# PEER encoder block on one core: four u products ahead of the sweep, dots earlier, and half of the one-hot rows of j on ScalarE

## The diff under test

PE: the u products of the first four pairs (`hid`) are issued within groups 2 and 3, at the places of HID_AT, and in the sweep PE stays four pairs ahead (AHEAD) instead of two; the key transfers follow. The G products move to the two PSUM banks 2 and 3, so that banks 4 to 7 are free for `hid`. ACT: for every second group of four tokens the one-hot rows of j are made on ACT (`spread_j`), as relu(1 - |j - iota|), and no longer on DVE; the `diag` of a step comes ahead of its `g_copy`. DVE: the second `top_experts` and the first dots of group 0 come ahead of residual 2 and 3 and their norms; no pick is left in group 0, and group 1 has one in each step. The buffer of tile 3's norm is laid out as four quarters. Some waits and the orders of QUERIES and PICKS are adapted.

```diff
@@ -48,11 +48,13 @@
 GB_ROWS = 8
 HALF = P // 2
 XH = 3
+AHEAD = 4
+HID_AT = [(2, 5), (2, 13), (3, 4), (3, 10)]
 SWEEP_FROM = (XH + 1) * TOPK
-PICKS = [(2, 0), (2, 1), (1, 0), (2, 2), (1, 1), (2, 3), (1, 2), (2, 4), (1, 3), (2, 5), (1, 4), (2, 6), (1, 5), (2, 7),
+PICKS = [(2, 0), (2, 1), (1, 0), (1, 1), (2, 2), (2, 3), (1, 2), (2, 4), (1, 3), (2, 5), (1, 4), (2, 6), (1, 5), (2, 7),
          (1, 6), (1, 7)]
-QUERIES = [("c", 0), ("c", 1), ("c", 2)] + [("ab", j) for j in range(4)] + [("c", 3)] \
-    + [("ab", j) for j in range(4, PH)] + [("c", j) for j in range(4, PH)] + [("d", j) for j in range(PH)]
+QUERIES = [("c", 0), ("c", 1), ("ab", 0), ("ab", 1), ("c", 2), ("ab", 2), ("ab", 3), ("ab", 4), ("c", 3)] \
+    + [("ab", j) for j in range(5, PH)] + [("c", j) for j in range(4, PH)] + [("d", j) for j in range(PH)]
 
 CONSTS = ["ident", "tri_f", "tri_b", "strict_f", "strict_b", "incl_f", "incl_b"]
 CONSTS += [f"off_{d}{l}" for d in "fb" for l in range(LEVELS)]
...
@@ -958,7 +960,8 @@
         UR = [R2[:, D * j:D * (j + 1)] for j in range(UN)]
         VR = [R2[:, D * (UN + j):D * (UN + j + 1)] for j in range(VN)]
         UD, VD = ([R2[:, a + 2048 * r:a + 2048 * (r + 1)] for r in range(2)] for a in (8192, 12288))
-        N2 = [R1B[:, 0:D], UD[0][:, 0:D], UD[0][:, D:2 * D], MIXT.rearrange("p k s -> p (k s)")[:, 2048:3072]]
+        N2 = [R1B[:, 0:D], UD[0][:, 0:D], UD[0][:, D:2 * D], MIXT[:, 0:4, 2 * P:4 * P]]
+        quarters = lambda ap: ap.rearrange("p (k n) -> p k n", k=4)
         DEC = UD[0]
         LN2B = VD[1][:, 0:D]
         OI, OJ = ([VD[1][:, a + 512 * r:a + 512 * (r + 1)].rearrange("p (t n) -> p t n", n=NK) for r in range(2)]
...
-        mixt = MIXT.rearrange("p k s -> p (k s)")
-        N2TD = mixt[:, 0:2048].rearrange("p (k n) -> p k n", k=KD)
-        GELD = [mixt[:, 3072 + 512 * r:3584 + 512 * r] for r in range(2)]
-        DG = [mixt[:, 3072 + P * r:3072 + P * (r + 1)] for r in range(DN)]
+        N2TD = MIXT[:, :, 0:2 * P]
...
@@ -1060,19 +1062,22 @@
             for half in range(2):
                 sp.wait_ge(sem("g_copy"), 16 * (half + 1))
                 sp.dma_start(g_dram[:, half], GA[:, half]).then_inc(sem(f"g_out{half}"), 16)
+                keys_u(2 + half)
             for half in range(2):
                 sp.wait_ge(*since(f"g_out{half}", 16))
             sp.wait_ge(sem("scores"), len(QUERIES))
             spilled(0)
             spilled(1)
+            keys_u(4)
+            keys_u(5)
             sp.wait_ge(sem("g_mm"), 64)
             keys_v(0)
             keys_v(1)
             sp.wait_ge(sem("h_mm"), 1)
             sp.dma_start(FINB, final_norm_w.partition_broadcast(P)).then_inc(sem("finb_in"), 16)
             for n in range(PAIRS):
-                if n + 2 < PAIRS:
-                    keys_u(n + 2)
+                if 6 <= n + AHEAD < PAIRS:
+                    keys_u(n + AHEAD)
                 if n >= 2:
                     keys_v(n)
...
@@ -1178,6 +1183,19 @@
                     act.wait_ge(sem("v_sum"), r + 1 - DN)
                 act_(DG[r % DN], ident, ACT.Copy, "diag", scale=WGT[g % 2][:, s:s + 1])
 
+            def spread_j(q):
+
+                t = DENSE[1] if q < 32 else DENSE[0]
+                if q % 32 == 1:
+                    act.wait_ge(*since("picked_t", 1 if q < 32 else 2))
+                if q >= 2:
+                    act.wait_ge(sem("g_mm"), q - 1)
+                for k in range(4):
+                    c = JP + 4 * (q % 32) + k
+                    nc.scalar.activation(OJ[1][:, k, :], iota_keys, ACT.Abs, scale=-1.0, bias=PICKT[t][:, c:c + 1])
+                act.drain()
+                act_(OJ[1], OJ[1], ACT.Relu, "oj", scale=-1.0, bias=1.0)
+
             def g_copy(q):
 
                 act.wait_ge(sem("g_mm"), q + 1)
@@ -1185,14 +1203,16 @@
                 if q in (32, 48):
                     act.wait_ge(*since(f"g_out{half}", 16))
                 act_(GA[:, half, :, c:c + 4].rearrange("p i t -> p t i"),
-                     PS[:, 6 + q % 2, :].rearrange("p (t i) -> p t i", t=4), ACT.Copy, "g_copy")
+                     PS[:, 2 + q % 2, :].rearrange("p (t i) -> p t i", t=4), ACT.Copy, "g_copy")
 
             def pair(n):
 
                 act.wait_ge(*since("hid_mm", n + 1))
+                if n == 0:
+                    act.wait_ge(sem("v_sum"), TOPK * XH)
                 if n >= 2:
                     act.wait_ge(*since("wd", 2 * (n - 1)))
-                act_(GELD[n % 2], PS[:, 4 + n % 4, :], ACT.Gelu, "geld")
+                act_(GELD[n % 2], PS[:, 4 + n % 4, :].rearrange("p (i n) -> p i n", i=2), ACT.Gelu, "geld")
 
             def finish(k, src, t):
 
...
@@ -1216,32 +1236,40 @@
             normed(2)
             queries(2)
             scores(2)
+            queries(3)
+            scores(3)
+            gates(1)
+            gelu(0)
             act.wait_ge(sem("out_mm"), T)
             rms(3)
             root(3)
-            for n in range(3, 8):
-                queries(n)
-                scores(n)
-            queries(8)
-            gates(1)
-            gelu(0)
             for g in range(1, 2 * PH + 1):
                 for s in range(TOPK):
                     if g == 1:
-                        scores(8 + s)
-                        if s == 7:
-                            normed(3)
-                        if s < TOPK - 1:
-                            queries(9 + s)
-                        if s == 12:
+                        if 1 <= s < 12:
+                            scores(3 + s)
+                        if s < 12:
+                            queries(4 + s)
+                        else:
+                            scores(2 * s - 9)
+                            if s == 12:
+                                normed(3)
+                            queries(2 * s - 8)
+                            scores(2 * s - 8)
+                            queries(2 * s - 7)
+                        if s == 15:
                             picked_gates(2)
-                    if (g, s) == (2, 0):
-                        picked_gates(1)
+                    if g == 2:
+                        if s == 0:
+                            scores(len(QUERIES) - 1)
+                        if s == 3:
+                            picked_gates(1)
+                    if g <= XH:
+                        diag(g - 1, s)
                     if 2 <= g < 4:
+                        spread_j(2 * (TOPK * (g - 2) + s) + 1)
                         g_copy(2 * (TOPK * (g - 2) + s))
                         g_copy(2 * (TOPK * (g - 2) + s) + 1)
-                    if g <= XH:
-                        diag(g - 1, s)
                     if s == 8 and g + 1 < 2 * PH:
                         gates(g + 1)
...
-                    v.tensor_scalar(OI[q % 2][:, k, :], iota_keys, PICKT[t][:, IP + c:IP + c + 1],
-                                    PICKT[t][:, GP + c:GP + c + 1], ALU.is_equal, ALU.mult)
-                c = JP + 4 * (q % 32)
-                v.tensor_tensor(OJ[q % 2], over_rows(iota_keys, 4), over_cols(PICKT[t][:, c:c + 4], NK), ALU.is_equal) \
-                    .then_inc(sem("oi"), 1)
+                    ins = v.tensor_scalar(OI[q % 2][:, k, :], iota_keys, PICKT[t][:, IP + c:IP + c + 1],
+                                          PICKT[t][:, GP + c:GP + c + 1], ALU.is_equal, ALU.mult)
+                if q % 2 == 0:
+                    c = JP + 4 * (q % 32)
+                    ins = v.tensor_tensor(OJ[0], over_rows(iota_keys, 4), over_cols(PICKT[t][:, c:c + 4], NK), ALU.is_equal)
+                ins.then_inc(sem("oi"), 1)
 
             def dot(g, s):
                 r = TOPK * g + s
                 dve.wait_ge(sem(f"u_row{s % UN}"), 16 * (r // UN + 1))
-                v.tensor_tensor_reduce(out=UR[s % UN], in0=UR[s % UN], in1=N2[tile_of(g)], scale=1.0, scalar=0.0,
+                u = quarters(UR[s % UN]) if tile_of(g) == 3 else UR[s % UN]
+                v.tensor_tensor_reduce(out=u, in0=u, in1=N2[tile_of(g)], scale=1.0, scalar=0.0,
                                        op0=ALU.mult, op1=ALU.add, accum_out=HID[g % 2][:, s:s + 1]) \
                     .then_inc(sem("u_dot"), 1)
...
@@ -1495,43 +1527,41 @@
             top_experts(0)
             residual(1)
             rms(1)
-            residual(2)
-            rms(2)
-            normed(1)
-            normed(2)
-            residual(3)
-            rms(3)
-            normed(3)
+            top_experts(1)
             for g in range(2 * PH + 1):
                 for s in range(TOPK):
+                    if (g, s) == (0, 2):
+                        residual(2)
+                        rms(2)
+                    if (g, s) == (0, 4):
+                        normed(1)
+                        normed(2)
+                    if (g, s) == (1, 3):
+                        residual(3)
+                        rms(3)
+                    if (g, s) == (1, 6):
+                        normed(3)
                     if g < 2 * PH:
                         dot(g, s)
```

(107 more changed lines are left out.)

## What the kernel has to compute

```python
q = (xt @ w_q).reshape(T, 8, 2, 128)
scores = einsum('thpd,hpnd->thpn', q, sub_keys)
s_top, i_top = lax.top_k(scores, 16)
cand = s_top[:, :, 0, :, None] + s_top[:, :, 1, None, :]      # 16 x 16 sums
f_s, f_i = lax.top_k(cand.reshape(T, 8, 256), 16)
experts = i * 128 + j                                         # of the chosen pair (i, j)
gates = softmax(f_s)
hid = gelu(einsum('td,ted->te', xt, u_tab[experts]))          # 128 experts per token, D = 1024
out = einsum('te,ted->td', gates * hid, v_tab[experts])       # tables of 16384 rows
```

## Where the time went without the edit

| | us |
|---|---|
| median of 3 runs (1923.04 to 1930.24) | 1925.0 |
| the profiled execution, its own time | 1936.61 |
| its span | 1934.8 |
| PE busy | 1702.2 (88%) |
| DVE busy | 1199.9 (62%) |
| ACT busy | 323.0 (17%) |
| POOL busy | 721.4 (37%) |
| chain of waits: PE / DMA / DVE / issue | 38% / 23% / 16% / 10% |

### One profiled run, no edit

How to read it: one execution, slowest core, us unless ns; L and a number is a source line. 1 busy time by engine, 2 the same in 40 slices (tenths; PEclk the granted TensorE clock), 3 DMA queues, 4 the chain that set the end, 5 groups by cost and what they waited for, 6 DMA issues and landing times.

```text
span 1934.8 us, 20173 instructions
## 1 busy us (share of the span) xinstructions
PE 1702.2 (88%) x7114; PEld 1150.5 (59%) x7114; DVE 1199.9 (62%) x2712; ACT 323.0 (17%) x571; POOL 721.4 (37%) x656
## 2 busy tenths in 40 slices
PE   7999799988995786676879999899899898999998
PEld 3454578677574564454646666556566565565664
DVE  4633443543439998888656676766676666766555
ACT  3213223221111112343300010010110000100001
POOL 0001644642013143343335445445445444454442
PEclk9999799999998898898989999899999999999999
DMA  8000000005134345586679999999899999999996
GB/s 315 1 1 1 1 1 1 1 1 207 44 141 155 107 144 173 189 307 209 218 277 389 364 361 403 350 363 391 333 387 360 354 386 339 367 380 353 391 356 242
DMA packets 117412, 452.74 MB, mean 234 GB/s; under 512 B 11456, under 2 KB 16832, under 8 KB 108608
## 3 DMA queue, kind: packets, MB, share of 16 engines
q0 software_dynamic: 73856, 268.48, 38.2%
q1 hardware_dynamic: 43456, 182.98, 24.2%
HBM read 440.92 MB, written 10.49 MB: 233 GB/s over the span
## 4 chain that ended last, share of the span: by engine, by line
PE 38%; DMA 23%; DVE 16%; issue 10%; POOL 7%; ACT 3%; DVEq 1%; POOLq 0%; SPq 0%
DMA R<-in_peer_u,SMALL 22%; POOL R L1115 5%; PE PS L758 4%; PE PS L1641 4%; PE PS L1600 3%; PE PS L1666 3%; PE PS L1653 3%; DVE H L1463 3%; PE PS L905 3%; PE PS L1573 2%; PE PS L913 2%; DVE R L1434 2%; PE PS L917 2%; ACT R1A L1122 2%; PE PS L1633 2%
## 5 line engine op out<-in xcount | busy, mean ns | idle before, releaser
L1115 POOL DMA_INDIRECT R<-in_peer_v,SMALL x256 | 294.3, 1150 | 657.8 <-DVE H L1463 422.0
L1666 PE MATMUL PS<-R,R1B 128*128 128x512 f32 x1024 | 468.7, 612 | 52.4 <-DVE R1B L1478 52.2
L1653 PE MATMUL PS<-MIXT,R 128*128 128x256 f32 x2048 | 455.4, 381 | 12.8 <-DMA R<-in_u_keys 12.8
L1653 PEld LDWEIGHTS PS<-MIXT,R 128*128 128x128 f32 x2048 | 391.2, 191 | 93.7 <-issue 29.7
L1666 PEld LDWEIGHTS PS<-R,R1B 128*128 128x128 f32 x1024 | 200.1, 197 | 286.5 <-issue 283.0
L1109 POOL DMA_INDIRECT R<-in_peer_u,SMALL x256 | 283.4, 1107 | 225.2 <-DVE SMALL L1434 85.4
L1434 DVE CUSTOM_DVE_ANT_0 R<-R,MIXT 128x1024 f32<-128x1024 f32 x128 | 156.8, 1225 | 202.0 <-DMA R<-in_peer_u,SMALL 201.9
L1463 DVE SCALAR_TENSOR_TENSOR H<-R,SMALL,H 128x1024 f32<-128x1024 f32 x208 | 266.8, 1283 | 21.2 <-DMA R<-in_peer_v,SMALL 17.8
L1434 DVE CUSTOM_DVE_ANT_0 R<-R,R1B 128x1024 f32<-128x1024 f32 x128 | 155.8, 1224 | 93.4 <-DMA R<-in_peer_u,SMALL 91.2
L1641 PE MATMUL PS<-R,MIXT 128*128 128x512 f32 x192 | 102.1, 657 | 82.3 <-ACT MIXT L1122 82.3
L1122 ACT ACTIVATE MIXT<-PS 128x512 f32<-128x512 f32 (+1 forms) x66 | 39.7, 606 | 405.9 <-PE PS L1653 339.3
(11 more groups left out here) (268 smaller groups left out, 2015.2 us busy)
## 6 DMA issues: line engine op xcount, KB each, us to landing
R<-in_u_keys SPq DMA_DIRECT2D x64, 1024.0 KB, 8.1
R<-in_peer_v SPq DMA_DIRECT2D x64, 1024.0 KB, 9.0
R1A<-in_peer_wq SPq DMA_DIRECT2D x2, 4096.0 KB, 17.7
g_spill<-R1A SPq DMA_DIRECT2D x2, 4096.0 KB, 15.0
CONST<-g_spill SPq DMA_DIRECT2D x16, 512.0 KB, 11.8
R1A<-in_w_in SPq DMA_DIRECT2D x4, 1152.0 KB, 10.3
R1A<-in_w_out SPq DMA_DIRECT2D x2, 2048.0 KB, 10.1
R<-in_peer_u,SMALL POOLq DMA_INDIRECT x256, 8.3
```

The costliest lines, as they stand in the source:

```text
L1115: pool.indirect_dma_start(VR[s % VN], None, peer_v[0], bass.IndirectOffsetOnAxis(ap=EXPERT[(g - 1) % 3][:, s:s + 1], axis=0)) \
L1653: ins = mm(PS[:, 4 + n % 4, 2 * P * i:2 * P * (i + 1)], u[:, i, k, :], N2TD[:, k, :], start=k == 0, stop=k == KD - 1)
L1666: ins = mm(PS[:, 2 * c + half, :], w[:, i, c, :], vd[:, i, 512 * half:512 * half + 512], start=False, stop=n == PAIRS - 1 and i == 1)
```

## Measured

The kernel now needs 0.71% less time.

The changed kernel took 1915.9 us, the kernel before 1928.5 us, medians of 8 runs each; the ratio is 0.9929 with a 95% interval of 0.9907 to 0.9951. That is 12.6 us or 0.7% less, where 33 us less had been forecast.

A forecast was written before the change was run, and what follows sets the result against it. DVE was taken to bound the time from 565 us until the last group before the sweep; 10, 5 and 18 us less sum to 33, so 1925 - 33 = 1892 us, between 1870 and 1918.

The forecast's parts named there:

- First step: DVE's hole ahead of 565 us: second top_experts and dots move in, picks go behind group 0; 10 us less.
- Second step: Groups 2 and 3: diag ahead of evictions cuts the 5.08 us cycle, PE takes four u products; 5 us less.
- Third step: The sweep: two u products and the wait for keys go, partly offset where transfers set the pace; 18 us less.
- The rival of about 1920 us: Groups 2, 3 and sweep: four products delay evictions by 28 us, DMA keeps the sweep's pace; no separate chance given.
- The rival with a table switch: ACT, groups 2 and 3: |x| forces two table loads per step, 82 us, about 1960 us; slower overall 0.07.

## Afterwards

### Why the prediction was right in direction and too high in size

**The direction.** The changed kernel took 1915.9 us, inside the range of 1870 to 1918 us but near its upper end, and 12.6 us less than before where 33 had been forecast. That it got faster owes more to luck than to the reasons given: 28 of the 33 us were booked on work moved into an early hole and out of the sweep, which earned nothing, and the step that holds the real gain was booked at 5.

**The main cause.** The gain comes from one swap on ACT. Before the change ACT made a step's two evictions of G, 1.95 us, and only then the diagonal of weights for which PE waited, so PE and ACT took turns in a loop of 5.08 us. With the diagonal first the loop is broken, and a step takes 4.4 us. That swap alone in the kernel before, with nothing else of the change, gave 1909.56 us and a ratio of 0.9900 (0.9864 to 0.9936), and shortened groups 2 and 3 from 191.4 to 170.8 us; the whole change gave 0.9929 (0.9907 to 0.9951). With the swap taken out of the changed kernel the ratio was 0.9966 (0.9928 to 1.0004), and groups 2 and 3 were 9.6 us longer. The other parts together added nothing that the times show.

**First step: 10 us from the hole in DVE's work ahead of 565 us. Wrong: it earned nothing.** DVE was indeed busy 18.16 of 20 us behind the hole. But the forecast had DVE bound the time until the last group before the sweep, and in the kernel before the chain of waits leaves DVE when group 1 begins and stays on PE, with short pieces of ACT, until 730 us:

```profile
634.83 1.23 DVE R L1434
...
636.93 3.67 PE PS L1641 x4
640.61 0.89 PE PS L1613 x8
641.50 6.92 PE PS L1600 x32
648.44 0.60 ACT R1B L1122
...
730.46 0.38 ACT R1B L1122
732.01 1.14 DVE R L1434
```

The work did move, and PE started group 1 at 592.2 instead of 636.9 us. But the step took only DVE's load for the limit and did not ask what PE would then carry in group 1. PE used to make five more queries while DVE picked experts in group 0; now they fall within group 1, where the chain of waits is v_sum, score, query on PE (9.8 us of the 10.8 us of a step with two tiles) and an eviction and the diagonal on ACT (0.9 us). DVE has 111.77 us of work in the 153 us from 592 to 745 us, and 22.2 us of its idle time is a single wait for an exp that ACT reaches only behind the evictions of those queries. Group 2 starts at 762.1 against 760.5 us. With the order of the front put back the kernel took 1919.35 us, ratio 0.9914 (0.9881 to 0.9947), no measurable difference. With DVE's second decode, some 15 us of work that needs no exp, moved ahead of that wait, group 2 started 12.8 us earlier and the kernel took 1909.28 us, ratio 0.9873 (0.9828 to 0.9919), which overlaps with that of the changed kernel.

**Second step: groups 2 and 3 shorter by 5 us. The mechanism was named, the sum was wrong.** They took 199.5 us against 191.4, 8.1 us more. The forecast had the diagonal ahead of the evictions, ACT's cycle of some 4.5 us (4.35 measured) and four u products of 7 us (27.7 us for all, by the kernel without them in these groups: 171.8 us). From these, 32 steps of 0.6 us (5.08 less 4.5) are 19 less and the products 28 more, 9 us longer and not 5 shorter: the forecast didn't follow from its own terms. To end 5 us shorter, 14 of the products' 28 us would have had to fit in idle time of PE, for which it gave no reason, and they cost their full length. The forecast also named the compare that DVE loses in each step as a gain. It has next to none: with all rows of j made on DVE again the cycle was 4.40 against 4.35 us, and the ratio 0.9893 (0.9844 to 0.9943). The change traded a step in which DVE has no idle time for one in which ACT has only 0.31 us.

**Third step: the sweep shorter by 18 us. About right in size, but no gain.** The two traces show 33.1 us less from the last v_sum to the end (949.8 against 982.9). But that stage took 949.8 to 962.9 us in the five kernels that have the products ahead (956.4 on average) and 974.4 to 982.9 us in the three that do not (979.0), which is 22.6 us apart. The forecast counted only the two products at the head of the sweep (13.81 us), while all four leave it (27.6 us), and let the pace of the transfers take about a third of the whole back. The products cost 27.7 us in groups 2 and 3, so what the sweep gains has been paid for: with them back in the sweep the kernel took 1916.7 us, ratio 0.9923 (0.9896 to 0.9950). The wait for keys at the start of the sweep, 12.3 us before the change and counted as an extra gain, came back as 10.72 us in that kernel and left no mark in the total.

**The sum.** By stage the two traces give +1.6, +8.1 and -33.1 us, together -23.4, where -10, -5 and -18 had been forecast; the medians of 8 runs give -12.6. With 22.6 us for the last stage in place of 33.1 the sum is -12.9, close to the medians; this is an estimate from single traces of eight kernels. By it the first step missed by 11.6 us, the second by 13.1, and the third was larger than forecast by 4.6.

**The rival of about 1920 us.** The forecast also named a slower outcome: the products cost their full 28 us and transfers keep the sweep's pace. The time came out near it, at 1915.9 us, and the first half is what was seen (27.7 us). The second half is not: the last stage did get shorter. The closeness is in part luck, as the front's 10 us are missing instead.

**The rival with a table switch.** It did not come true. The profile lists 47 table loads (37 and 10 by line) against 46 before the change (36 and 10), so |x| and the clamp stand between evictions without a switch. The Trainium skill, ScalarE: Activation LUTs, section "Table sets: the hidden batching unit", says that cheap functions, abs and relu among them, are in every set; by that rule no switch was to be feared, and this trace agrees.

### What to carry to other kernels

When two engines take turns in a loop, look first at the order of the short operation that the other one waits for: moving 0.37 us ahead of 1.95 us of other work on the same engine was the whole gain that the times show here. Before crediting work that is moved into a hole or to another engine, write down the load of every engine in the stage that it enters, from start to start and not by summed durations. When work of an engine is moved between two stages, count what it costs in the one and gives back in the other before calling the shorter stage a gain: four products of 6.9 us cost 27.7 us here, and the total stayed where it was.

### What the runs showed of the hardware

Successive short operations overlap in the records. On DVE four rows of 128 elements with a duration of 1.11 us were followed by the next operation after 1.03 us, and a 128x512 compare of 0.68 us after 0.60 us, which makes a step of 4.40 us out of what adds up to 4.9 us. On ACT four |x| rows, 0.39 us each, took 1.27 us together. The Trainium skill, ScalarE: Activation LUTs, section "What ACT_TABLE_LOAD costs", has about 93 ns of overlap between successive ACTIVATEs; by it four of 0.39 us would come to 1.28 us, an estimate, and the trace agrees.
